# First mixer: the lower matrix formed a second time, unturned, on VectorE instead of by transposes

### What is the reference?

```python
def gated_delta_rule(q, k, v, beta, g):
    ...
    decay = jnp.exp(jnp.where(incl, g_cum[..., :, None] - g_cum[..., None, :], -jnp.inf))
    k_beta = k * beta[..., None]
    a_low = jnp.where(strict, jnp.einsum('bhncd,bhnsd->bhncs', k_beta, k) * decay, 0.0)
    eye = jnp.eye(CHUNK, dtype=q.dtype)
    rhs = jnp.concatenate([v * beta[..., None], k_beta * jnp.exp(g_cum)[..., None]], axis=-1)
    sol = lax.linalg.triangular_solve(eye + a_low, rhs, left_side=True, lower=True,
                                      unit_diagonal=True)
    u, w = sol[..., :dv], sol[..., dv:]
    attn_intra = jnp.einsum('bhncd,bhnsd->bhncs', q, k) * decay
    ...
```

### What does the change do?

The turned matrix AT stays. A second decay is formed with the opposite sign from the same rows in bank 6: the difference is held at 0 from below into X, and ScalarE takes the exponential of its negative. VectorE multiplies it by beta per row and by the key products in bank 4, which are symmetric, into DT. GpSimd masks that with the new matrix `above1` into U, and VectorE subtracts U from the identity. The eight transposes of slot 5 and ScalarE's copy out of bank 5 are gone.

```diff
+    m["above1"] = m["below1"].T
 # ScalarE
-            def make_a(h):
-                act.wait_ge(amt_done, h + 1)
-                act.activation(DT[:, :, :], blocks4(5), ACT.Copy).then_inc(a_made, 1)
...
                 act.activation(DT[:, :, :], DT[:, :, :], ACT.Exp).then_inc(dt_made, 1)
+                act.activation(X[:, :, :], X[:, :, :], ACT.Exp, scale=-1.0)
                 act.activation(eG[:, :], ps[:, 6, :], ACT.Exp).then_inc(eg_made, 1)
...
-                make_a(p)
 # VectorE
-                bank_of = (4, 6, 7, 6, 7, 6, 7, 6, 7)
-                dve.wait_ge(*((amt_done, h + 1) if n == 0 else (y_done, 9 * h + n)))
+                bank_of = (None, 6, 7, 6, 7, 6, 7, 6, 7)
+                dve.wait_ge(*((near_made, h + 1) if n == 0 else (y_done, 9 * h + n)))
...
-                    dve.tensor_tensor((T if n == 2 else U)[:, :, :], one, bank(bank_of[n]), ALU.subtract).then_inc(t_made, 1)
+                    dve.tensor_tensor((T if n == 2 else U)[:, :, :], one, bank(bank_of[n]) if n else U[:, :, :], ALU.subtract).then_inc(t_made, 1)
...
                 for c in range(TT):
                     e = dve.scalar_tensor_tensor(DT[:, c, :], ps[:, 6, c * P:(c + 1) * P], cols[:, 0, c, p:p + 1], mat("cap"), ALU.subtract, ALU.min)
+                for c in range(TT):
+                    e = dve.tensor_scalar(X[:, c, :], ps[:, 6, c * P:(c + 1) * P], cols[:, 0, c, p:p + 1], 0.0, ALU.subtract, ALU.max)
                 e.then_inc(e_min, 1)
...
                 if p:
                     state(g, 0, 2)
+                dve.wait_ge(eg_made, p + 1)
+                dve.wait_ge(attn_made, p + 1)
+                for c in range(TT):
+                    e = dve.scalar_tensor_tensor(DT[:, c, :], ps[:, 4, c * P:(c + 1) * P], cols[:, 1, c, p:p + 1], X[:, c, :], ALU.mult, ALU.mult)
+                e.then_inc(a_made, 1)
                 dve.wait_ge(kt_done, p + 1)
 # GpSimd, second of the four masks
+                        pool.wait_ge(a_made, p + 1)
+                        near = mat("above1").unsqueeze(1).to_broadcast([P, TT, P])
+                        pool.tensor_tensor(U[:, :, :], DT[:, :, :], near, ALU.mult).then_inc(near_made, 1)
                         pool.wait_ge(eg_made, p + 1)
                         pool.wait_ge(qkn_made, p + 1)
                         pool.tensor_tensor(qd[:, r, :], qkvz[:, r, 0, :], eG[:, :], ALU.mult).then_inc(qd_made, 1)
-                        pool.wait_ge(a_made, p + 1)
 # TensorE
-                elif slot == AMT_AT:
-                    pe.wait_ge(am_made, 4 * p + 1)
-                    pe.wait_ge(attn_made, p + 1)
-                    for c in range(TT):
-                        m = pe.transpose(ps[:, 4, cs(c)], AM[:, 0, c, :], mat("ident"))
-                    for c in range(TT):
-                        m = pe.transpose(ps[:, 5, cs(c)], AT[:, c, :], mat("ident"))
-                    m.then_inc(amt_done, 1)
...
                         pe.wait_ge(t_made, 9 * p + 3 * k + 3)
+                        if k == 0:
+                            pe.wait_ge(a_made, p + 1)
...
                         if k == 1:
-                            pe.wait_ge(a_made, p + 1)
+                            pe.wait_ge(attn_made, p + 1)
```

More of the change, by code:

```diff
@@ L45 @@
 NVEC = _at
-MATS = ("ident", "ones", "rot", "prefix", "suffix", "future", "cap", "below1", "below4", "below16", "below64")
+MATS = ("ident", "ones", "rot", "prefix", "suffix", "future", "cap", "below1", "below4", "below16", "below64", "above1")
 MAT = {m: i for i, m in enumerate(MATS)}
@@ L74 @@
 AGAIN = HEADS
-ROWS_AT, KK_AT, KT_AT, AMT_AT, SUMS_AT = 0, 1, 3, 5, 25
+ROWS_AT, KK_AT, KT_AT, SUMS_AT = 0, 1, 3, 25
 INVERSE_AT = {"square": 7, "cube": 9, "turn0": 10, "scale1": 12, "first1": 13, "second1": 15, "third1": 17, "turn1": 18,
@@ L79 @@
 W_AT, VN_AT, OS_AT, OSS_AT = 0, (1, 5, 9, 15), (3, 7, 12, 17), 20
-FIRST_HEAD = {0: 5, 1: 6, 3: 8, 5: 10, 7: 12, 9: 13, 10: 14, 12: 15, 13: 17, 15: 18, 17: 19, 18: 21, 20: 22, 21: 23, 23: 25, 25: 26, 26: 27, 28: 29, 30: 30}
+FIRST_HEAD = {0: 5, 1: 6, 3: 8, 7: 12, 9: 13, 10: 14, 12: 15, 13: 17, 15: 18, 17: 19, 18: 21, 20: 22, 21: 23, 23: 25, 25: 26, 26: 27, 28: 29, 30: 30}
 OUT_EARLY = [(c, kc) for kc in range(6) for c in (0, 1)]
@@ L353, in build @@
          dt_made, tb_made, kk_done, attn_qk_done, at_made, attn_made, qd_made, kt_done, vt_done, kdkbe_made, vb_made,
-         am_made, amt_done, t_made, ti_made, x_done, x_made, y_done, w_done, w_made, vn_done, vn_made, os_done, s_made,
+         am_made, near_made, t_made, ti_made, x_done, x_made, y_done, w_done, w_made, vn_done, vn_made, os_done, s_made,
          o_sq, oss_done, o_ln, o_rstd, o_scaled, om_made) = [
@@ L358, in build @@
                 "rows_done", "eg_made", "oag_made", "e_min", "dt_made", "tb_made", "kk_done", "attn_qk_done", "at_made",
-                "attn_made", "qd_made", "kt_done", "vt_done", "kdkbe_made", "vb_made", "am_made", "amt_done", "t_made",
+                "attn_made", "qd_made", "kt_done", "vt_done", "kdkbe_made", "vb_made", "am_made", "near_made", "t_made",
                 "ti_made", "x_done", "x_made", "y_done", "w_done", "w_made", "vn_done", "vn_made", "os_done", "s_made",
@@ L388, in build @@
             tb_made, kk_done, attn_qk_done, at_made, attn_made, qd_made, kt_done, vt_done, kdkbe_made, vb_made,
-            amt_done, w_done, w_made, o_sq, oss_done, om_made, o_rstd)
+            near_made, w_done, w_made, o_sq, oss_done, om_made, o_rstd)
         part_hi, part_lo, prod_done, weights_summed, forked, combined = vn_made, s_made, vn_done, am_made, x_made, t_made
```

### What did one profiled run look like?

The page is one execution under the profiler, slowest core; times in us unless marked ns, Lnnn a source line. Parts: engine busy times, 40 slices in busy tenths (PEclk is TensorE's granted clock), DMA queues, the critical chain, the costliest instruction groups (busy, mean ns, idle before and its releaser), DMA issues.

```text
span 2194.3 us, 31665 instructions
## 1 busy us (share of the span) xinstructions
PE 2159.3 (98%) x12186; PEld 1825.0 (83%) x12186; DVE 1338.9 (61%) x2000; ACT 1027.5 (47%) x1558; POOL 307.9 (14%) x255
## 2 busy tenths in 40 slices
PE   8999999999999999999999999999999999999998
PEld 6888888789989988877899899878777778888887
DVE  6655656479759733554697497466576555555522
ACT  5445555345325434665444254265566554444312
POOL 0211112220000120003200000200010043222211
PEclk9999999999999999999999999999999999999999
DMA  3311111122323322201223223321221132222221
GB/s 140 115 58 39 53 45 40 58 96 78 117 81 112 116 96 77 96 20 53 82 81 132 77 97 135 135 96 39 72 73 42 69 115 96 96 96 96 96 96 58
DMA packets 31665, 184.82 MB, mean 84 GB/s; under 512 B 3104, under 2 KB 7712, under 8 KB 11312
## 3 DMA queue, kind: packets, MB, share of 16 engines
q1 hardware_dynamic: 29520, 175.42, 22.4%
q0 software_dynamic: 2016, 7.60, 1.1%
HBM read 178.78 MB, written 7.37 MB: 85 GB/s over the span
## 4 chain that ended last, share of the span: by engine, by line
PE 92%; DVE 4%; ACT 2%; issue 1%; DMA 0%; SPq 0%; POOL 0%; DVEq 0%; POOLq 0%; ACTq 0%
PE ps L2314 25%; PE ps L2316 25%; PE ps L2315 25%; PE ps L2646 2%; PE ps L3134 1%; PE ps L2640 1%; PE ps L3117 1%; PE ps L3077 1%; PE ps L2909 1%; PE ps L3144 1%; PE ps L2949 1%; PE ps L2667 1%; DVE wl L1233 0%; DVE sq L2003 0%; DMA raw<-in_stream 0%
## 5 line engine op out<-in xcount | busy, mean ns | idle before, releaser
L2314 PE MATMUL ps<-xh,wh 128*128 128x512 f32 (+1 forms) x1584 | 603.7, 381 | 3.2 <-POOL xl L2264 2.1
L2316 PE MATMUL ps<-xh,wl 128*128 128x512 f32 (+1 forms) x1584 | 578.2, 365 | 0.0
L2315 PE MATMUL ps<-xl,wh 128*128 128x512 f32 (+1 forms) x1584 | 576.8, 364 | 0.0
L1233 DVE TENSOR_TENSOR wl<-raw,wh 128x2048 fp32r<-128x2048 f32 x104 | 241.3, 2321 | 232.3 <-ACT wh L514 232.3
L2314 PEld LDWEIGHTS ps<-xh,wh 128*128 128x128 f32 x1584 | 299.4, 189 | 53.8 <-issue 11.9
L2316 PEld LDWEIGHTS ps<-xh,wl 128*128 128x128 f32 x1584 | 298.4, 188 | 49.3
L2315 PEld LDWEIGHTS ps<-xl,wh 128*128 128x128 f32 x1584 | 299.3, 189 | 43.7 <-issue 4.3
L514 ACT ACTIVATE wh<-raw 128x2048 fp32r<-128x2048 f32 x104 | 198.8, 1912 | 233.4 <-PE ps L2316 233.2
L2316 PE MATMUL ps<-part_h,wl 128*128 128x512 f32 x512 | 201.7, 394 | 0.0
L2315 PE MATMUL ps<-part_l,wh 128*128 128x512 f32 x512 | 200.6, 392 | 0.0
L2314 PE MATMUL ps<-part_h,wh 128*128 128x512 f32 x512 | 199.7, 390 | 0.0
(11 more groups left out here) (418 smaller groups left out, 3899.2 us busy)
## 6 DMA issues: line engine op xcount, KB each, us to landing
raw<-in_stream SPq DMA_DIRECT2D x158, 1024.0 KB, 4.8
hankd<-tabd SPq DMA_DIRECT2D x1, 3072.0 KB, 16.4
hank<-hankd POOLq DMA_DIRECT2D x4, 768.0 KB, 5.0
hT<-in_xT SPq DMA_DIRECT2D x4, 512.0 KB, 6.3
keepd<-hT POOLq DMA_DIRECT2D x1, 2048.0 KB, 10.0
hT<-keepd POOLq DMA_DIRECT2D x8, 256.0 KB, 4.7
out<-hT SPq DMA_DIRECT2D x8, 256.0 KB, 2.6
raw<-in_stream SPq DMA_DIRECT2D x2, 512.0 KB, 8.0
```

Source lines behind the costliest of these rows:

```text
L1233: dve.tensor_tensor(wl[:, s, :], raw[:, s, :], wh[:, s, :].bitcast(F32), ALU.subtract).then_inc(lo_made, 1)
L2314: pe.matmul(out, w_hi, a_hi, start=start, stop=False)
L2315: pe.matmul(out, w_hi, a_lo, start=False, stop=False)
L2316: return pe.matmul(out, w_lo, a_hi, start=False, stop=stop)
```

### How long did it take before?

| | us |
|---|---|
| median of 3 executions | 2196.57 (2196.49 to 2196.8) |
| the profiled execution, its own time | 2196.2 |
| its span | 2194.3 |
| TensorE matmuls busy | 2159.3 (98%) |
| VectorE busy | 1338.9 (61%) |
| ScalarE busy | 1027.5 (47%) |
| GpSimd busy | 307.9 (14%) |
| granted TensorE clock | 0.999 |

### What was predicted before the run?

The prediction took TensorE to bound heads 1 to 6 of the first mixer. Terms of -0.3 us for those six, +1.7 us for head 0 and +1.6 us for the last summed to +3.0 us: 2199.5 us, range 2195.0 to 2203.5.

### Did it help?

New time over old: 1.0033, so close to no change.

The changed kernel took 2203.78 us in the median (2202.81 to 2205.52) against 2196.49 us (2196.14 to 2196.8) before: ratio 1.0033, 95% interval 1.0024 to 1.0043. It is 7.3 us slower; the forecast was 2199.5 us, 3.0 us slower, with a range up to 2203.5 us.

A forecast was written before the change was run, and what follows sets the result against it.

The forecast's parts named there:

- TensorE sets the pace: Heads 1 to 6, first mixer: TensorE bounds the stage; taking eight transposes out of slot 5 saves 0.87 us a head.
- vn comes 1.6 us later and half of that becomes a wait: Heads 1 to 6: first new values 1.6 us later, about 0.85 us slack, remaining 0.8 us a TensorE wait per head.
- U ends half a microsecond ahead of the square: Middle heads: the longer chain to U (VectorE products, GpSimd mask) still ends about half a microsecond before the square, an estimate.
- The term of head 0: Head 0: key transposes already wait for eG, which comes later, and U ends later than its slot: +1.7 us.
- The term of the last head: Last head: TensorE already waits for vn, loses 1.6 us, saves 0.87 us, then waits for U about as much: +1.6 us.
- The strongest way to the other side: Added VectorE and ScalarE work overlaps tighter, delay absorbed, saving of 8 x 0.87 us kept: 2189.6 us; over 0.2% faster: chance 0.08.

The follow-up runs named there:

- the removal alone: Kernel before with seven of the eight transposes left out and nothing added: 2191.35 us, ratio 0.9976.
- the delay alone: Kernel before, transposes kept, with only the four new subtractions and the second exponential added, their result unused: 2206.71 us, ratio 1.0040.
- GpSimd kept still: Changed kernel with one wait more, holding GpSimd's later products back until VectorE has written U: 2201.58 us, ratio to before 1.0019.

### Why the prediction failed on the size

The main cause of the outcome: the added decay work stands ahead of vn and eG, values that TensorE needs next. The four subtractions and the exponential alone, put into the kernel before, cost 9.7 us; leaving out seven of the eight transposes alone gave 5.7 us. Moving the added work behind vn brought the changed kernel from 2203.78 to 2197.16 us, level with before. In the six middle heads cost and saving cancel (+0.16 us); the loss stands in head 0 (+2.41 us) and above all in the last head (+4.36 us).

The step that TensorE sets the pace and that the eight transposes are worth 0.87 us a head was right in the middle heads: seven of eight brought 0.77 us each (7/8 of 0.87 is 0.76). It did not hold in the last head, where the removal alone brought 0.31 us: TensorE waited there for a VectorE difference, and that wait grew from 0.21 to 0.98 us.

The step that vn comes 1.6 us later and half of that becomes a wait was right: vn came 1.56 us later, the delay alone cost the six middle heads 0.81 us each, and with the transposes gone they ended 0.16 us longer in sum, where 0.3 us shorter was forecast.

The step that U ends half a microsecond ahead of the square in the middle heads, an estimate for which the prediction gives no row, was wrong: it ended 0.05 us ahead. That cost little there (with GpSimd kept still the six heads were 0.56 us shorter together, about what the forecast lacked), but it shows the mis-sized term. VectorE's subtraction took 0.69 us before, with one input from PSUM; at that size U would have ended some 0.8 us ahead. It now has both inputs in SBUF, it met a GpSimd product, and it took 1.46 us. Held clear of GpSimd it took 0.68 us in the last head. The Trainium skill says in "SBUF — State Buffer", section "Who interferes with whom", that a VectorE instruction with two SBUF inputs contends with a GpSimd instruction that reads SBUF. The trace agrees: 0.68 us apart from GpSimd, 1.41 to 1.77 us beside it.

The term of head 0, +1.7 us, measured +2.41 us. The delay of eG had the forecast size (the key transposes came 1.54 us later); the square then came another 0.77 us later, behind U. Keeping GpSimd still gave 0.75 us of that back.

The term of the last head, +1.6 us, measured +4.36 us, and this is the step that failed and took the time out of the range. The prediction added a later vn (1.6 us) to a wait for U that just eats up the saved transposes. Three parts are seen in the trace. vn came 1.55 us later, as forecast. The next output-projection block came another 1.53 us later though the transposes were gone, because it waited for a VectorE difference that is queued behind the new products and that took 1.41 instead of 0.69 us beside GpSimd; the forecast looked at U alone and missed this reader. Then the granted clock fell to 0.50, for which the prediction had no term: the square and the block behind it took 2.82 us instead of 1.65 us, and the outputs ahead of the square 0.83 instead of 0.44 us, 1.56 us together. Of the 4.64 us in sum, 0.28 us came back behind. With GpSimd held still the last head was 2.33 us shorter in the profiled execution, though the clock still fell. The delay alone, without any change to U, cost the last head 3.18 us: 1.56 us by the later vn, and 1.62 us because the matmuls behind it, with no wait between them, took 4.16 instead of 2.54 us at the lower clock. No run kept the clock up while leaving the waits, so what the waits would have cost without it is read from these rows and was not measured apart.

The strongest way to the other side, that the delay is absorbed and the whole saving kept (2189.6 us), did not come: the waits stand in every head.

### What carries over to other kernels?

When work is moved off a busy engine, look at what the helpers' new operations stand ahead of in program order: here an exponential and four subtractions in front of the value TensorE needed next cost more than the eight transposes they replaced, and with the same operations queued or signalled a few places later the six dense heads kept 4.66 us of the saving. Price the first and the last pass of a loop from their own rows, and follow every reader of a delayed engine, because where TensorE already waits a saving on it is worth little and a delay counts in full. Look for a lower granted clock behind a wait that grows: here it cost about as much again as the later vn. Before moving an operand from PSUM to SBUF, see whether GpSimd is running at that moment.

### What did the runs show of the hardware?

In the last head of the changed kernel TensorE waited 2.36 us and then 2.62 us, and was busy 2.16 of 4 us and 1.22 of 2 us from 382 us on; 3 us at a granted clock of 0.50, 1.2 GHz, followed. With only the first wait of 2.36 us, or with the second down to 0.36 us, the clock fell as well, to 0.50 and 0.58, sooner behind it; with waits of 1.31 and 2.62 us it fell to 0.50 behind the second. It stayed at 1.00 in that head before the change, with a wait of 0.81 us and 3.19 of 4 us busy, and in head 0 of the changed kernel, with waits of 1.42 and 1.62 us. At 0.50 the stretch from the vn matmul to the transposes took 4.16 us instead of 2.54 us.

A VectorE operation with two SBUF inputs that began beside a GpSimd product ended 0.55 us after that product: 1.41 to 1.77 us instead of 0.68 us. The GpSimd product that began beside such an operation was longer too: 1.73 us instead of 1.27 us for the mask AM in the last head.
